# Rows for the gather in natural column order, with a stationary operand that takes every eighth column

## The chip, the cores and the metric

The kernel runs on one core of one Trainium2 chip. The metric is the device time of one launch in microseconds (us); lower is better.

## The reference

One step of a hybrid encoder trunk of depth 1, for 256 prompt rows and 64 sample rows (320 tokens of 1024 columns). A combined projection feeds chunked attention and a gated MLP; a layer norm gives the rows `x`. Then comes a mixture of experts, which is where the change lies: every token picks 8 of 64 SwiGLU experts, and the chosen tokens' rows are multiplied with that expert's weights.

```python
scores = sigmoid(h @ router_w)                  # h: 320 x 1024
...                                             # top 4 of 8 groups, then the top 8 experts of each token
def expert_block(args):
    tok_b, w_b, e = args
    xb = h[tok_b]                               # the gather: rows of the tokens that chose expert e
    a = xb @ exp_w1[e]                          # 1024 x 256
    g = xb @ exp_w3[e]
    return ((silu(a) * g) @ exp_w2[e]) * w_b[:, None]
routed = segment_sum(y_slots, slot_tok)
x = layer_norm(ALPHA * x + routed + shared)
x = x + sigmoid(x @ ple_w_gate) * (p @ ple_w_proj)
```

All is float32.

## The kernel before, in words

The program is written by hand as one instruction stream for each engine, joined by semaphores; each engine works its stream off in order, and TensorE (PE in the profile) takes its instructions in the order in which they are written.

**Stages.** Projection, attention and gated MLP come first (to about 255 us of the span), then the layer norm, the router and the shared expert (to about 313 us), then 16 expert steps of four experts each (to about 831 us), then the last norm and the gate.

**The gather as a matrix product.** The rows `x` of the 320 tokens lie in `xs` (128 partitions x 3 token tiles x 1024 columns). For the gather each float32 value is split in two float32r parts: the high part is a rounded copy, the low part is what is left. Both are kept in `xrows`, a view of the buffer `parts`. ScalarE (ACT) makes the three high parts (L744); GpSimd (POOL) makes the low part of tile 0 (L590), VectorE (DVE) those of tiles 1 and 2 (L1176). The low part of tile 2, which has only 64 rows, lies in the upper 64 partitions beside its high part, so that there are five pairs (part, tile). `pick` holds for each token row and each of 256 slots (four experts of 64) a one or a zero.

`gather(n, g)` (L1543) has, for two of the eight groups `k` of 128 columns, five matmuls that accumulate: stationary operand 128 x 128 from `xrows`, moving operand `pick[:, t, :]` with 256 columns. A step has four such calls, 40 matmuls; each call ends with a copy by ACT from PSUM to `xgT` (L753).

**The order of the columns.** The weights of an expert are loaded with eight consecutive rows of `exp_w1` on one partition (`e (p k) h -> e p (k h)`), so group `k` of the product must take columns k, k + 8, k + 16, ... of `x`. Before, the copies into `xrows` put the columns into that order: they read `xs` at every eighth column and write 128 neighbours. So the stationary operand at L1543 is contiguous.

**An expert step on PE**, in the order of its stream: the up products of two pairs of experts (L1578), two gathers for the next step, four transposes of the hidden rows (`turn_hidden`, L1587; its stationary operand is `hid[:, j, k::2]`, every second column), two more gathers, the table of slots (L1551), the down products (L1594), the scatter back to tokens (L1608). The first step differs: it waits for `pick_ready` and `xrows_ready`, makes two gathers, then waits for `pick_bf_ready` before the table of slots, and has the other two gathers between its first up products.

**Before the first step** DVE makes `pick` (L1157), the two low parts (L1176), the columns `attrs` of weights in bf16 (L1181, L1184) and `pick_bf` (L1157 again), in this order. ACT makes the high parts and after them copies the shared expert's output out of PSUM (L748), for which PE's products at L1559 wait from the fifth on. SyncE (SP) waits for `shared_added` and then for `xrows_ready` before it loads over `xs`.

Of the kernel before, what the change touches and what calls it, by code (L numbers as in the profile page):

```python
# [25 lines left out]
F32 = mybir.dt.float32  # L26
# [3 lines left out]
ALU = mybir.AluOpType  # L30
ACT = mybir.ActivationFunctionType
# [3 lines left out]
P = 128  # L35
ROWS = (128, 128, 64)
# [10 lines left out]
def trunk_step(nc, x_prompt, x_sample, cache_k, cache_v, p_prompt, p_sample, ln_in_g, ln_in_b, w_in,  # L47
# [5 lines left out]
    KD = D // P  # L53
# [24 lines left out]
    with ExitStack() as ctx:  # L78
        def sb(name, shape, dt=F32):
            return ctx.enter_context(nc.sbuf_tensor(name, shape, dt))  # L80

        def sem(name):
            return ctx.enter_context(nc.semaphore(name))
# [4 lines left out]
        xs = sb("xs", [P, 3, D])  # L88

        parts = sb("parts", [P, 2 * 3 * D], F32R)  # L90
        xT = parts[:, 0:2 * KD * TOK].rearrange("p (h k t) -> p h k t", h=2, k=KD)
        xrows = parts[:, :].rearrange("p (h t k c) -> p h t k c", h=2, t=3, k=KD)
        wr = sb("weight_ring", [P, 2, KD, CH])
        split = sb("split", [P, 4, 2, 4 * P], F32R)

# [26 lines left out]
        PS = ctx.enter_context(nc.psum_tensor("PS", [P, 8, 512], F32))  # L122
# [196 lines left out]
        xrows_high = sem("xrows_high")  # L319
        xrows_ready = sem("xrows_ready")  # L320
# [50 lines left out]
        def cols(t):  # L371
            return slice(P * t, P * t + ROWS[t])
# [140 lines left out]
        def _(pool):  # L513
# [70 lines left out]
            for tile in range(2):  # L584
                for half in range(2):
# [1 line left out]
                    low_half(wr[:, 1, 4 * half:4 * half + 4, P * tile:P * tile + P], split[:, 2 * tile + half, :, :], w_low)  # L587

            pool.wait_ge(xrows_high, 1)
            pool.tensor_tensor(xrows[:, 1, 0, :, :], xs[:, 0, :].rearrange("p (c k) -> p k c", k=KD),  # L590
                               xrows[:, 0, 0, :, :].bitcast(F32), ALU.subtract).then_inc(xrows_ready, 1)
            pool.memset(mean_w, 1.0 / D)
            pool.wait_ge(acc_scaled, 3)
            pool.wait_ge(shared_copied, KD)
# [21 lines left out]
        def _(act):  # L616
# [53 lines left out]
            for i in range(4 * (CHUNK_STEPS - FIRST_STEPS)):  # L670
# [6 lines left out]
                if i // 4 < 3:  # L677
                    t = i // 4
# [61 lines left out]

            act.wait_ge(half_used, 2 * SHARED_T + 8)
            for t in range(3):
                x = xs[0:ROWS[t], t, :].rearrange("p (c k) -> p k c", k=KD)
                nc.scalar.activation(xrows[0:ROWS[t], 0, t, :, :], x, ACT.Copy).then_inc(xrows_high, 1)  # L744

            for k in range(KD):
                act.wait_ge(shared_ps, k + 1)
# [117 lines left out]
        def _(dve):  # L865
# [212 lines left out]
            for t in range(3):  # L1078
                dve.wait_ge(out_ps, t + 1)
                b = (4, 6, 0)[t]  # L1080
                x = xs[0:ROWS[t], t, :]
# [89 lines left out]

            for t in range(1, 3):
                dve.wait_ge(xrows_high, t + 1)
                x = xs[0:ROWS[t], t, :].rearrange("p (c k) -> p k c", k=KD)
                low = xrows[0:P, 1, 1, :, :] if t == 1 else xrows[64:P, 0, 2, :, :]
                nc.vector.tensor_tensor(low, x, xrows[0:ROWS[t], 0, t, :, :].bitcast(F32), ALU.subtract).then_inc(xrows_ready, 1)  # L1176

            for i in range(3):
                for at, k in ((0, NE), (NE, 4)):
# [123 lines left out]
        def _(pe):  # L1303
# [21 lines left out]
            for c in range(2):  # L1325
                for j in range(JW):
                    ins = pe.transpose(PS[:, 6 + c, P * j:P * (j + 1)], ck[:, c, P * j:P * (j + 1)], ident[:, :])
# [32 lines left out]
            def query(h, t):  # L1360
                return qback[64 * (h % 2):64 * (h % 2) + 64, h // 2, cols(t)]

            def head(tile, h, c):
                return zt[64 * (h % 2):64 * (h % 2) + 64, tile + h // 2, c]
# [5 lines left out]
            for g in range(8):  # L1370
                ins = pe.transpose(PS[:, 6 + g // 4, P * (g % 4):P * (g % 4 + 1)], ws[:, g, :], ident[:, :])
# [7 lines left out]
            for h in range(HEADS):  # L1379
                par, i = h % 2, h // 2  # L1380
                ins = pe.matmul(PS[:, 2 * par + i // 2, 256 * (i % 2):256 * (i % 2) + 256],
                                query(h, 1), head(K0, h, slice(0, 2 * P)), start=True, stop=True)
# [12 lines left out]
            for h in range(HEADS):  # L1395
                ins = pe.matmul(PS[:, h % 2, P * (h // 2):P * (h // 2 + 1)],
                                query(h, 0), head(K0, h, slice(0, P)), start=True, stop=True)
# [3 lines left out]
            for w in range(2):  # L1401
                if w:
                    pe.wait_ge(score_ready, 4)
                for h in range(4 * w, 4 * w + 4):
                    par, i = h % 2, h // 2
                    for c, (key, n) in enumerate(((ckT[64 * par:64 * par + 64, i, :], 256), (head(K0, h, slice(256, TOK)), DH))):
                        ins = pe.matmul(PS[0:DH, 4 + 2 * par + i % 2, 256 * c:256 * c + n], query(h, 2), key,
                                        start=True, stop=True)
# [6 lines left out]
            for t in range(3):  # L1415
                n = ROWS[t]
                for g in range(8):
                    par = slice(64 * (g % 2), 64 * (g % 2) + 64)
                    ins = pe.matmul(PS[par, g // 2, cols(t)], vn[0:n, t, 64 * g:64 * g + 64], wsT[0:n, g, 0:n],
                                    start=True, stop=True)  # L1420
# [70 lines left out]
            for t in range(3):  # L1491
                for j in range(KD):
                    ins = pe.transpose(PS[0:ROWS[t], (4, 6, 0)[t] + j // 4, P * (j % 4):P * (j % 4 + 1)], woT[:, j, cols(t)], ident[:, :])
# [10 lines left out]
            for k in range(KD):  # L1504
                for wp, xp in ((0, 0), (0, 1), (1, 0)):
                    at = (wp * KD + k) * NE
                    ins = pe.matmul(PS[:, 6, 0:TOK], marks[:, at:at + P], xT[:, xp, k, :], start=(k == 0 and (wp, xp) == (0, 0)),
                                    stop=(k == KD - 1 and wp == 1))
# [11 lines left out]
            for t in range(3):  # L1520
                ins = pe.transpose(PS[0:ROWS[t], 7, NE * t:NE * (t + 1)], scoreT[0:NE, cols(t)], ident[0:NE, 0:NE])
# [10 lines left out]
            for t in range(3):  # L1532
                ins = pe.matmul(PS[:, 7, 3 * NE:4 * NE], onesb[0:ROWS[t], :], mask[0:ROWS[t], t, :], start=(t == 0), stop=(t == 2))
# [5 lines left out]
            def gather(n, g):  # L1539

                for k in range(2):
                    for part, t in ((0, 0), (1, 0), (0, 1), (1, 1), (0, 2)):
                        ins = pe.matmul(PS[:, g % 2, 256 * k:256 * k + 256], xrows[:, part, t, 2 * g + k, :],  # L1543
                                        pick[:, t, :], start=(t == 0 and part == 0), stop=(t == 2))
                ins.then_inc(gather_ps, 1)

# [22 lines left out]
            def expert_step(n, expert, first=False, last=False):  # L1569
# [27 lines left out]
                def gather_next(g):  # L1597
                    if g >= 2:
                        pe.wait_ge(gathered_ready, 4 * n + g + 3)
                    gather(n + 1, g)  # L1600
# [12 lines left out]
                if first:  # L1613

                    pe.wait_ge(shared_hid, 2)
                    pe.wait_ge(sw2_loaded, 16)
                    for k in range(KD):
                        if k >= 4:
                            pe.wait_ge(shared_copied, k - 3)
                        shared_down(k)  # L1620
                    pe.wait_ge(pick_ready, 3)
                    pe.wait_ge(xrows_ready, 3)
                    gather(0, 0)
                    gather(0, 1)
                    pe.wait_ge(pick_bf_ready, 3)
                    slot_table(0)
                    pe.wait_ge(shared_copied, KD)
                    for g in range(4):
                        pe.wait_ge(gathered_ready, g + 1)
                        up(0, range(2 * g, 2 * g + 2))  # L1630
                        if g < 2:
                            gather(0, g + 2)
                else:
                    pe.wait_ge(gathered_ready, 4 * n + 4)
                    pe.wait_ge(acc_added, KD * n - 1)
                    up(0, range(KD))
# [64 lines left out]
            for i in range(2):  # L1701
                ins = pe.matmul(PS[:, MEAN_BANK, 0:TOK], mean_w, part_sum[:, i, :], start=(i == 0), stop=(i == 1))
# [4 lines left out]
            for k in range(KD):  # L1707
                pe.wait_ge(squared, k + 1)
                ins = pe.matmul(PS[:, VAR_BANK, 0:TOK], mean_w, squares[:, k, :], start=(k == 0), stop=(k == KD - 1))
# [73 lines left out]
```

## Time and profile before

| what | value |
|---|---|
| time, median of 3 runs | 895.85 us (888.97 to 900.4) |
| the profiled execution's own time | 891.24 us |
| its span, from the first to the last instruction | 889.5 us |
| mean granted TensorE clock | 0.979 |
| PE busy | 830.3 us (93%) |
| DVE, ACT, POOL busy | 388.4, 265.9, 44.6 us |
| moved from and to HBM | 245.62 and 3.03 MB |

PE is a matmul's time in the array, PEld the loading of its stationary operand (LDWEIGHTS), which can run beside the matmul before it. Matmuls are pipelined: the listed time of one is longer than the distance from one to the next, so a rate is read from a run of several. A line such as L1543 is the line of the kernel that issued the instruction.

### The profile page before, as it was taken

Reading aid. Unit: us, or ns where it says so; the run is one execution under the profiler, and the core shown is the slowest. Engines: PE = TensorE matmul, PEld = TensorE weight load, DVE = VectorE, ACT = ScalarE, POOL = GpSimd, SP = SyncE. Lnnn points to the kernel's source line nnn. Section 1 sums busy time; section 2 is a strip of 40 time slices with the busy share of each in tenths; the row PEclk is TensorE's granted clock in tenths of the full one; section 3 lists DMA queues with packets and bytes.
Section 4 is the critical chain, followed back from the end, with each engine's and each line's share of the span. In section 5 each row is a group of like instructions: output and inputs, shape, how many; then the busy total and the mean of one; then the engine's idle time right before and its main releaser. Section 6 shows DMA issues by size and latency. Waiting matters only on the chain.

```text
span 889.5 us, 13632 instructions
## 1 busy us (share of the span) xinstructions
PE 830.3 (93%) x5015; PEld 573.9 (65%) x5015; DVE 388.4 (44%) x845; ACT 265.9 (30%) x499; POOL 44.6 (5%) x57
## 2 busy tenths in 40 slices
PE   4999899889989799999999999999999999979887
PEld 3899799879988545554654645555464464543577
DVE  7343575747468824224314413422431441340574
ACT  2244466733423412211211221221121022021453
POOL 3200100000002300000000000000000000000300
PEclk9999999989999999999999999999999999999999
DMA  9744424417790059999999999999999999995001
GB/s 306 200 163 160 157 97 141 160 49 280 293 381 6 1 198 424 380 389 384 426 384 383 424 387 386 424 381 386 384 424 389 381 424 387 385 421 195 1 1 60
DMA packets 66043, 249.03 MB, mean 280 GB/s; under 512 B 5856, under 2 KB 37040, under 8 KB 41440
## 3 DMA queue, kind: packets, MB, share of 16 engines
q1 hardware_dynamic: 64848, 244.70, 69.7%
q0 software_dynamic: 1152, 3.95, 1.6%
q8 instruction: 17, 0.28, 0.1%
q14 instruction: 10, 0.08, 0.0%
q10 hardware_dynamic: 16, 0.02, 0.0%
HBM read 245.62 MB, written 3.03 MB: 280 GB/s over the span
## 4 chain that ended last, share of the span: by engine, by line
PE 84%; DVE 8%; DMA 3%; ACT 2%; issue 2%; SPq 0%; ACTq 0%; DVEq 0%; PEldq 0%
PE PS L1578 25%; PE PS L1341 20%; PE PS L1594 13%; PE PS L1608 9%; PE PS L1543 9%; PE PS L1718 3%; DMA weight_ring<-in_w_in_dram 2%; DVE xs L905 1%; DMA weight_ring<-in_shared_w_dram 1%; PE PS L1587 1%; DVE xs L895 1%; DMA expert_ring<-in_ln_in_b_dram 1%; PE PS L1551 1%; DVE z L1181 1%; DVE parts L1176 1%
## 5 line engine op out<-in xcount | busy, mean ns | idle before, releaser
L1578 PE MATMUL PS<-expert_ring,z 128*64 128x512 f32 x1024 | 227.1, 601 | 6.5 <-issue 6.5
L1341 PE MATMUL PS<-parts,split 128*128 128x320 f32 x1344 | 201.8, 312 | 7.0 <-DVE parts L1060 3.3
L1341 PEld LDWEIGHTS PS<-parts,split 128*128 128x128 f32 x1344 | 199.9, 190 | 8.2 <-PEq L1483 3.5
L1578 PEld LDWEIGHTS PS<-expert_ring,z 128*64 128x64 f32 x1024 | 72.6, 138 | 147.8 <-issue 147.5
L1594 PE MATMUL PS<-expert_ring,z 128*64 128x512 f32 x512 | 113.7, 596 | 0.0
L931 DVE TENSOR_TENSOR split<-weight_ring,split 128x512 fp32r<-128x512 f32 x106 | 72.5, 692 | 92.6 <-ACT split L634 92.3
L1216 DVE TENSOR_TENSOR split<-PS,split 128x512 fp32r<-128x512 f32 x64 | 44.3, 692 | 142.9 <-ACT split L777 142.4
L634 ACT ACTIVATE split<-weight_ring 128x512 fp32r<-128x512 f32 x112 | 69.7, 630 | 116.2 <-PE PS L1341 98.5
L1203 DVE SCALAR_TENSOR_TENSOR z<-PS,z 128x256 f32<-128x256 f32 x32 | 15.5, 485 | 190.8 <-ACT z L768 190.8
L768 ACT ACTIVATE z<-PS 128x256 f32<-128x256 f32 x32 | 12.3, 384 | 284.7 <-PE PS L1578 284.7
L1543 PEld LDWEIGHTS PS<-marks,parts 128*128 128x128 f32 x640 | 78.7, 191 | 14.5 <-issue 14.3
L1543 PE MATMUL PS<-marks,parts 128*128 128x256 f32 x640 | 85.0, 287 | 0.0
L1608 PEld LDWEIGHTS PS<-marks,split 128*128 128x128 f32 x512 | 75.2, 188 | 14.0 <-issue 13.0
L1608 PE MATMUL PS<-marks,split 128*128 128x320 f32 x512 | 80.4, 314 | 0.0
L1594 PEld LDWEIGHTS PS<-expert_ring,z 128*64 128x64 f32 x512 | 34.6, 136 | 65.7 <-issue 65.4
L777 ACT ACTIVATE split<-PS 128x512 fp32r<-128x512 f32 x64 | 38.3, 598 | 80.6 <-PE PS L1594 80.6
L1220 DVE TENSOR_TENSOR z<-z,PS 128x320 f32<-128x320 f32 x128 | 54.3, 484 | 11.7 <-PE PS L1608 10.1
L753 ACT ACTIVATE z<-PS 128x512 f32<-128x512 f32 x64 | 38.2, 597 | 55.5 <-PE PS L1543 55.5
L1718 PE MATMUL PS<-parts,split 128*128 128x320 f32 x192 | 30.9, 322 | 3.5 <-ACT expert_ring L855 1.9
L1718 PEld LDWEIGHTS PS<-parts,split 128*128 128x128 f32 x192 | 29.7, 198 | 4.4 <-issue 4.2
L602 POOL TENSOR_TENSOR expert_ring<-z 128x320 f32<-128x320 f32 x1 | 0.9, 873 | 517.4 <-DVE z L1220 517.4
L1315 PE MATMUL PS<-ident 128*128 128x128 f32 x100 | 15.0, 321 | 11.2 <-DVE vareps L891 9.4
(232 smaller groups left out, 571.5 us busy)
## 6 DMA issues: line engine op xcount, KB each, us to landing
expert_ring<-in_exp_w_dram SPq DMA_DIRECT2D x192, 1024.0 KB, 10.0
weight_ring<-in_w_in_dram SPq DMA_DIRECT2D x36, 512.0 KB, 4.3
weight_ring<-in_w_out_dram SPq DMA_DIRECT2D x8, 512.0 KB, 4.5
expert_ring<-in_ple_w_gate_dram SPq DMA_DIRECT2D x2, 2048.0 KB, 10.3
weight_ring<-in_w_branch_a_dram SPq DMA_DIRECT2D x4, 512.0 KB, 3.4
weight_ring<-in_w_branch_b_dram SPq DMA_DIRECT2D x4, 512.0 KB, 4.6
weight_ring<-in_shared_w_dram SPq DMA_DIRECT2D x4, 512.0 KB, 8.2
xs<-in_x_prompt_dram SPq DMA_DIRECT2D x2, 512.0 KB, 4.2
```

What stands on the lines that cost most here:

```text
L634: nc.scalar.activation(split[:, 2 * (place % 2) + half, 0, :].rearrange("p (k n) -> p k n", k=4), raw, ACT.Copy)\
L753: nc.scalar.activation(xgT[:, 2 * g:2 * g + 2, :].rearrange("p k s -> p (k s)"), PS[:, g % 2, :], ACT.Copy)\
L777: nc.scalar.activation(ysplit[:, j, 0, 512 * half:512 * half + 512], PS[:, 5 + half, :], ACT.Copy)\
L931: nc.vector.tensor_tensor(parts[:, 1, :, :], raw, parts[:, 0, :, :].bitcast(F32), ALU.subtract).then_inc(w_low, 1)
L1216: nc.vector.tensor_tensor(ysplit[:, j, 1, c], PS[:, 5 + half, :], ysplit[:, j, 0, c].bitcast(F32), ALU.subtract).then_inc(y_low, 1)
L1220: nc.vector.tensor_tensor(accT[:, q, :], accT[:, q, :], PS[:, SCAT_BANK[q], 0:TOK], ALU.add)\
L1341: ins = pe.matmul(out, w[:, wp, :], xT[:, xp, k0 + k, :], start=(start and k == 0 and (wp, xp) == (0, 0)), stop=(stop and k == 3 and wp == 1))
L1543: ins = pe.matmul(PS[:, g % 2, 256 * k:256 * k + 256], xrows[:, part, t, 2 * g + k, :], pick[:, t, :], start=(t == 0 and part == 0), stop= ...
L1578: ins = pe.matmul(PS[c, 2 + j, :], xgT[:, k, P * j + 64 * e:P * j + 64 * e + 64], w13(j, e, k), start=(k == 0), stop=(k == KD - 1))
L1594: ins = pe.matmul(PS[c, 5 + half, :], hidT[:, j, k, c], w2(j, e, k, half), start=(k == 0), stop=(k == 1))
L1608: ins = pe.matmul(PS[:, SCAT_BANK[q], 0:TOK], ysplit[:, j, part, P * q:P * (q + 1)], scat[:, j, 0:TOK], start=(j == 0 and part == 0), stop ...
L1718: ins = pe.matmul(PS[:, tile % 2, 0:TOK], w[:, wp, :], xT[:, xp, k, :], start=(k == 0 and (wp, xp) == (0, 0)), stop=(k == KD - 1 and wp == 1))
```

## The change

`xrows` becomes a plain copy of the rows: the view has no group dimension, the copies and subtractions on ACT, POOL and DVE read and write neighbouring columns, and the gather's stationary operand is `xrows[:, part, t, 2 * g + k::8]`, 128 columns of four bytes that lie 32 bytes apart. The values, the number of instructions and all waits stay as they were.

```diff
-        xrows = parts[:, :].rearrange("p (h t k c) -> p h t k c", h=2, t=3, k=KD)
+        xrows = parts[:, :].rearrange("p (h t d) -> p h t d", h=2, t=3)
...
-            pool.tensor_tensor(xrows[:, 1, 0, :, :], xs[:, 0, :].rearrange("p (c k) -> p k c", k=KD),
-                               xrows[:, 0, 0, :, :].bitcast(F32), ALU.subtract).then_inc(xrows_ready, 1)
+            pool.tensor_tensor(xrows[:, 1, 0, :], xs[:, 0, :], xrows[:, 0, 0, :].bitcast(F32), ALU.subtract).then_inc(xrows_ready, 1)
...
-                x = xs[0:ROWS[t], t, :].rearrange("p (c k) -> p k c", k=KD)
-                nc.scalar.activation(xrows[0:ROWS[t], 0, t, :, :], x, ACT.Copy).then_inc(xrows_high, 1)
+                nc.scalar.activation(xrows[0:ROWS[t], 0, t, :], xs[0:ROWS[t], t, :], ACT.Copy).then_inc(xrows_high, 1)
...
-                x = xs[0:ROWS[t], t, :].rearrange("p (c k) -> p k c", k=KD)
-                low = xrows[0:P, 1, 1, :, :] if t == 1 else xrows[64:P, 0, 2, :, :]
-                nc.vector.tensor_tensor(low, x, xrows[0:ROWS[t], 0, t, :, :].bitcast(F32), ALU.subtract).then_inc(xrows_ready, 1)
+                low = xrows[0:P, 1, 1, :] if t == 1 else xrows[64:P, 0, 2, :]
+                nc.vector.tensor_tensor(low, xs[0:ROWS[t], t, :], xrows[0:ROWS[t], 0, t, :].bitcast(F32), ALU.subtract).then_inc(xrows_ready, 1)
...
-                        ins = pe.matmul(PS[:, g % 2, 256 * k:256 * k + 256], xrows[:, part, t, 2 * g + k, :],
+                        ins = pe.matmul(PS[:, g % 2, 256 * k:256 * k + 256], xrows[:, part, t, 2 * g + k::KD],
                                         pick[:, t, :], start=(t == 0 and part == 0), stop=(t == 2))
```

## Rows read from the trace of the kernel before

**Rows 1.** The page: busy time by engine, and the last chain by line.

```profile
PE 830.3 (93%) x5015; PEld 573.9 (65%) x5015; DVE 388.4 (44%) x845; ACT 265.9 (30%) x499; POOL 44.6 (5%) x57
...
PE PS L1578 25%; PE PS L1341 20%; PE PS L1594 13%; PE PS L1608 9%; PE PS L1543 9%; PE PS L1718 3%; DMA weight_ring<-in_w_in_dram 2%; DVE xs L905 1%; DMA weight_ring<-in_shared_w_dram 1%; PE PS L1587 1%; DVE xs L895 1%; DMA expert_ring<-in_ln_in_b_dram 1%; PE PS L1551 1%; DVE z L1181 1%; DVE parts L1176 1%
```

**Rows 2.** The last chain, a projection run and one expert step: start us, us, what.

```profile
113.15 56.52 PE PS L1341 x384
...
458.67 2.59 PE PS L1543 x20
461.25 0.48 PE PS L1587 x4
461.74 2.39 PE PS L1543 x20
464.53 7.04 PE PS L1594 x32
471.56 4.96 PE PS L1608 x32
476.52 13.88 PE PS L1578 x64
```

**Rows 3.** One step as a window: busy by engine, PEclk, DMA share, GB/s.

```profile
444.78:476.52 31.74, 31.74 (x181) 17.11 (x182) 10.27 (x26) 6.04 (x11) 0.00 (x0) 1.00 0.96 396
```

**Rows 4.** Groups by line and shape, the gather's loads: busy us, mean ns | idle.

```profile
L1543 PEld LDWEIGHTS PS<-marks,parts 128*128 128x128 f32 x640 | 78.7, 191 | 14.5 <-issue 14.3
```

**Rows 5.** The same view, other loads of the stationary operand.

```profile
L1578 PEld LDWEIGHTS PS<-expert_ring,z 128*64 128x64 f32 x1024 | 72.6, 138 | 147.8 <-issue 147.5
...
L1587 PEld LDWEIGHTS PS<-ident,z 128*128 128x128 f32 x64 | 8.9, 208 | 0.1
...
L1493 PEld LDWEIGHTS PS<-ident,z 128*128 128x128 f32 x16 | 1.7, 140 | 2.1 <-ACT z L723 2.1
...
L1357 PEld LDWEIGHTS PS<-ident,z 128*64 128x64 f32 x12 | 1.2, 111 | 0.9 <-DVE expert_ring L959 0.7 <-DVE expert_ring L976 0.2
```

**Rows 6.** Timeline of weight loads: start us, us from first to last, what.

```profile
272.06 0.57 PEld L1307 LDWEIGHTS PS<-ident,xs 64*128 64x128 f32 x8 [0.34 <-DVE xs L905]
...
460.98 0.56 PEld L1587 LDWEIGHTS PS<-ident,z 128*128 128x128 f32 x4
```

**Rows 7.** Groups by line and shape on ACT and DVE.

```profile
L931 DVE TENSOR_TENSOR split<-weight_ring,split 128x512 fp32r<-128x512 f32 x106 | 72.5, 692 | 92.6 <-ACT split L634 92.3
...
L744 ACT ACTIVATE parts<-xs 128x1024 fp32r<-128x1024 f32 x2 | 4.0, 2076 | 5.2 <-PE PS L1341 5.2
...
L716 ACT ACTIVATE parts<-z 128x320 fp32r<-128x320 f32 x8 | 3.0, 453 | 0.0
...
L1176 DVE TENSOR_TENSOR parts<-xs,parts 128x1024 fp32r<-128x1024 f32 x1 | 2.8, 2756 | 1.8 <-ACT parts L744 1.8
...
L1176 DVE TENSOR_TENSOR parts<-xs,parts 64x1024 fp32r<-64x1024 f32 x1 | 2.0, 2003 | 0.0
...
L1034 DVE TENSOR_TENSOR parts<-z,parts 128x1280 fp32r<-128x1280 f32 x1 | 1.5, 1493 | 1.3 <-ACT parts L694 1.3
...
L694 ACT ACTIVATE parts<-z 128x1280 fp32r<-128x1280 f32 x1 | 1.3, 1271 | 0.5 <-DVE z L1032 0.5
```

**Rows 8.** The last chain just before the first expert step.

```profile
294.32 4.06 ACT parts L744 x2
...
301.19 2.00 DVE parts L1176
...
312.69 0.59 PE PS L1551 x6
```

**Rows 9.** Timeline of the same stretch, work beside the chain.

```profile
295.57 1.07 DVE L1157 TENSOR_TENSOR marks<-z 128x256 fp32r<-128x256 f32 x3
...
296.47 2.89 POOL L590 TENSOR_TENSOR parts<-xs,parts 128x1024 fp32r<-128x1024 f32 x1 [7.94 <-ACT parts L744]
...
304.86 2.78 PE L1543 MATMUL PS<-marks,parts 128*128 128x256 f32 x20
```

## Prediction

> **What bounds the kernel now.** I read the page first: PE is busy for 93% of the span, and the last chain lies on PE lines for 84% of it, the gather (L1543) for 9% [rows 1]. Then I followed the chain through one expert step. It is PE work without a hole: 2.59 + 0.48 + 2.39 us of gather, transposes and gather, the small slot table, 7.04 of down products, 4.96 of scatter, 13.88 of up products [rows 2]. The window of a step says the same: 31.74 us long, PE busy for 31.74 of them at a granted clock of 1.00, which is 2.4 GHz, with DVE at 10.27 and ACT at 6.04 [rows 3]. The transfers are the second limit, at 0.96 of their time, so a step could hardly be shorter, but a longer one leaves them room. Whatever is added to a gather matmul in a step is therefore added to the time.
>
> Next the distance between two gather matmuls. Twenty of them, with 256 moving columns, take 2.39 us in the chain, 120 ns each; the projection's 384, with 320, take 56.52, 147 ns each [rows 2]. The 64 columns more cost 27 ns, 0.42 a column, one in each cycle of 2.4 GHz. So 256 columns take 107 ns, and 13 ns are handover. The load runs beside the matmul before it. The trace lists 191 ns for the load of 128 columns [rows 4] and 138 for the up products' load of 64 [rows 5]: 53 ns for 64 columns, 0.83 ns a column, hence 106 ns for 128 and a fixed 85 ns that overlaps. So the load is hidden, but with hardly anything to spare (106 against 107). That is the point on which the change turns.
>
> **Part 1: copies before the first step (a gain).** The copies on ACT, POOL and DVE stay the same in number, and read neighbours now. On ACT 320 contiguous columns take 453 ns and 1280 take 1271 [rows 7]: 0.85 ns a column and 180 fixed, so 1.05 us for 1024, where 2.08 is spent now. On DVE 512 take 692 and 1280 take 1493 [rows 7]: 1.04 ns a column and 158 fixed, so 1.23 us, where 2.76 and 2.00 are spent. The chain runs through two copies on ACT from 294.32 on, both subtractions on DVE to 303.19, and on over DVE's `attrs` and `pick_bf` to the slot table on PE at 312.69 [rows 8]. After the change ACT ends its second copy at 294.32 + 2.10 = 296.42; DVE is held by `pick` until 296.64 [rows 9], so its subtractions end at 296.66 + 2 x 1.23 = 299.1. The third copy (done at 297.5) comes in time. The gain is 303.19 - 299.1 = 4.1 us, and DVE's own list stays the latest. POOL's subtraction now runs from 296.47 to 299.36 [rows 9], long before the first gather at 304.86, so it is free either way; if it slows DVE's first subtraction beside it (2.76 against 2.00 now), the gain is 3.3. ACT is free 3.1 us earlier for the shared expert's copies, for which PE's L1559 waits, so the first gather comes forward as well. SP's wait for `xrows_ready` is behind its wait for `shared_added`, which falls later, so no load moves.
>
> **Part 2: the strided load (a loss).** 640 loads [rows 4] read four bytes every 32. No row shows PE reading its stationary operand so, and the bounds are these. From below: the matmul still has 256 columns to stream, so the distance can't go under 107 ns; a gain would be 13 ns at most, and nothing in the rows speaks for it, so 120 is the floor that I use. From above: the time grows with the bytes spanned and never levels off.
>
> The nearest row on PE is L1587: its stationary operand takes every second column, 8 bytes apart. Its load is listed with 208 ns against 140 for the contiguous transposes of L1493, the same shape and type [rows 5]. Four of them take 0.48 us, 120 ns each, with half the moving columns of a gather [rows 2]. Contiguous loads of 128 columns follow each other every (0.57 - 0.14) / 7 = 61 ns at most [rows 6]. So a step of two columns makes a load about twice as long, and here the load sets the distance: the array does not read strided weights for free.
>
> The nearest rows with this very step of 32 bytes, in this buffer, are the copies: ACT (2076 - 180) / 1024 = 1.85 ns a column, DVE (2003 - 158) / 1024 = 1.80 [rows 7]. Two engines with different contiguous paces (0.85 and 1.04) come to the same strided one, which looks like a limit of the memory and not of the engine. L1587 fits: 120 ns for 128 columns is 0.94 a column at 8 bytes, half of that. I take the pace of the copies: 128 x 1.80 to 1.85 = 230 to 237 ns for a load, and 0 to 13 ns of handover, 230 to 250 in all; middle 240, which is also twice L1587's distance.
>
> The Trainium skill ("SBUF — State Buffer", in the section "Door 1: The DMA port swizzle") speaks against the change: it says that SBUF is read in 16-byte lines, that an access on a new line each time pays a penalty, and that at least two hits on a line are needed for full speed. By it each of the 128 columns here pays, but L1587, with two hits on a line, would be at full speed; its 208 against 140 ns says that it is not, and the measurement decides.
>
> So the distance grows by 240 - 120 = 120 ns. Of the 640 matmuls the first 20 lie in PE's wait for DVE before the slot table: they start at 304.86 and the table at 312.69 [rows 8, 9], and 20 x 0.24 = 4.8 us fit also after the chain has moved forward by 4.1. The other 620 are exposed: 620 x 0.120 = 74.4 us, 4.8 us in each full step. The first load of a run is no exception: it already delays the first run by some 0.2 us (2.59 against 2.39) [rows 2]. Nobody else suffers: ACT's copy after each ten matmuls has more time, the next step's up products come 12 us after the last gather, and the transfers fall to about 0.83 of their time.
>
> **Sum.** 891.24 (the profiled execution: span 889.5 and 1.7 around it) - 4.1 + 74.4 = 961.5 us. The median of the runs shown is 4.6 above that execution, within the spread of the runs.
>
> **Rivals.**
> *Columns alone count* (the other side). The load takes 0.83 ns a column whatever the step, since this type is read at half the transposes' pace anyway ((140 - 111) / 64 = 0.45 ns a column [rows 5]), and the gap to the next read is already paid for. It decides up to a distance of 120 ns, that is 0.94 ns a column. Then only part 1 is left: 891.24 - 4.1 = 887.1. For it: L1587 too comes to 120 ns and no more. Against it: the copies' 1.8 ns at this step. The Trainium skill ("TensorE: Matmul & The Clock Gate", section "LDWEIGHTS (loading the stationary operand)") gives the load as columns divided by 1.2, in ns, with no word on stride: 107 ns here. The contiguous rows agree with it; L1587 does not.
> *A fixed surcharge.* What L1587 pays, 208 - 140 = 68 ns, is added once to the gather's 106: 174 ns, up to 187 with handover. Then 620 x (54 to 67) = 33 to 42 us, 921 to 929. For it: the same engine. Against it: half the step.
> *No levelling off.* The cost goes with the bytes spanned, 0.45 x 8 = 3.6 ns a column, 464 ns a load: 620 x 0.344 = 213 us, 1100. For it: doubling the step doubled L1587's load. Against it: both copies level off at 1.8.
>
> **How the numbers follow.** The pace of the copies gets 0.74, columns alone 0.10, the surcharge 0.08, no levelling off 0.08. The first alone gives 955 to 968 (230 to 250 ns); with 0.98 ns a column for L1587 by its listed length (0.45 + 68 / 128), doubled, and 13 of handover it is 265 ns and 977, and the slowest run lies 9 above the profiled one: 986. The range takes in the surcharge too, from 918, and leaves out the two ends. A measurement of this kernel can tell about 2% from no change, 18 us. Slower 0.90; within 2% 0.09 (columns alone); faster 0.01.
>
> **What the changed profile would show.** L1543's loads listed with 310 to 335 ns instead of 191; twenty gathers in some 4.8 us instead of 2.39; a step of 36.5 us, still all PE; L1543 at 16% of the chain; the copies of L744 near 1.05 us, L1176 near 1.23, the slot table some 4 us earlier; transfers at 0.83. If L1543's loads stay at 191 and the step at 31.74, columns alone count and I am wrong in part 2. If the loads are long but the step is not, the load has more cover than I read.

## The result, and the profile after

The changed kernel takes 968.55 us (median of 3 runs, 967.91 to 968.61), the kernel before 895.85. The ratio is 1.0825, with a 95% interval of 1.0774 to 1.0876: slower by some 73 us. The profiled execution took 968.61 us with a span of 966.9, that is 77.4 more than the span before. Most line numbers are one to three lower than before; the gather is L1540 now.

The page of the changed kernel, busy time and last chain by line:

```profile
PE 912.6 (94%) x5015; PEld 655.5 (68%) x5015; DVE 387.6 (40%) x845; ACT 263.2 (27%) x499; POOL 44.1 (5%) x57
...
PE PS L1575 23%; PE PS L1338 17%; PE PS L1540 16%; PE PS L1591 12%; PE PS L1605 8%; PE PS L1715 2%; DMA weight_ring<-in_w_in_dram 2%; DVE xs L903 1%; DMA weight_ring<-in_shared_w_dram 1%; PE PS L1584 1%; DVE xs L893 1%; DMA expert_ring<-in_ln_in_b_dram 1%; PE PS L1548 1%; SPq L463 1%; DVE z L1155 1%
```

The number of PE instructions is the same, its busy time is 82 us more, and the gather has gone from 9% to 16% of the chain [rows 1]. One expert step in the last chain (start us, us, what):

```profile
444.40 5.13 PE PS L1540 x20
449.52 0.49 PE PS L1584 x4
450.02 4.79 PE PS L1540 x20
454.81 0.41 PE PS L1548 x6
455.21 7.04 PE PS L1591 x32
462.25 4.96 PE PS L1605 x32
467.21 13.88 PE PS L1575 x64
```

Against [rows 2] nothing but the gather has moved: 5.13 for 2.59 and 4.79 for 2.39. The same step as a window (length, then busy time by engine, granted clock, share and rate of the transfers):

```profile
444.40:481.10 36.70, 36.70 (x179) 22.07 (x179) 10.27 (x26) 6.04 (x11) 0.00 (x0) 1.00 0.84 344
```

36.70 us for 31.74 [rows 3], PE still busy throughout, at the same granted clock; the transfers have room now (0.84 for 0.96). Groups by line and shape of the changed kernel:

```profile
L1540 PEld LDWEIGHTS PS<-marks,parts 128*128 128x128 f32 x640 | 157.8, 339 | 14.7 <-issue 14.6
...
L742 ACT ACTIVATE parts<-xs 128x1024 fp32r<-128x1024 f32 x2 | 2.0, 1050 | 5.2 <-PE PS L1338 5.2
L1173 DVE TENSOR_TENSOR parts<-xs,parts 64x1024 fp32r<-64x1024 f32 x1 | 1.2, 1218 | 0.0
L1173 DVE TENSOR_TENSOR parts<-xs,parts 128x1024 fp32r<-128x1024 f32 x1 | 1.2, 1212 | 0.0
```

A strided load is listed with 339 ns for 191 [rows 4]; the copies take half of what they took [rows 7]. But the copies gained less than they saved. The last chain before the first step:

```profile
298.18 3.12 DVE marks L1155 x3
301.31 1.14 DVE parts L1173
...
302.47 1.22 DVE parts L1173
...
306.10 0.63 DVE z L1178 x6
...
306.75 5.88 DVE z L1155 x3
...
312.67 0.60 PE PS L1548 x6
```

and from the timeline of the same stretch:

```profile
296.86 2.95 ACT L742 ACTIVATE parts<-xs 128x1024 fp32r<-128x1024 f32 x3 [5.18 <-PE PS L1338]
...
298.00 2.35 POOL L590 TENSOR_TENSOR parts<-xs,parts 128x1024 fp32r<-128x1024 f32 x1 [6.92 <-ACT parts L742]
...
305.98 5.11 PE L1540 MATMUL PS<-marks,parts 128*128 128x256 f32 x20
...
307.00 4.33 POOL L594 TENSOR_TENSOR z<-z,weight_ring 128x1920 f32<-128x1920 f32 x1 [6.51 <-ACT z L746]
...
311.29 2.05 POOL L597 TENSOR_TENSOR z<-z 128x320 f32<-128x320 f32 x2
```

From the first copy to the slot table it is 312.67 - 296.86 = 15.8 us; before it was 312.69 - 294.32 = 18.4 [rows 8]. The two makings of the pick matrices have become longer, 3.12 for 1.07 [rows 9] (3.20 by the timeline) and 5.88 for `pick_bf`, where the chain of the kernel before has 2.30. Work of POOL runs beside both: L590 beside the first, L594 and L597 beside the second.

The 77.4 us of the two spans add up so: 2.5 before the first copy (where the two programs do not differ), -2.6 from there to the slot table, 7.6 in the first step (from the slot table to the second step's up products: 357.12 - 312.67, where it was 349.56 - 312.69), 14 further steps with 36.70 - 31.74 = 4.96 each, 69.4; that is 76.9, and 0.5 is left for the end.

**How the runs are compared.** The start of the first copy lies between 294.3 and 303.7 us in the twelve traces of this study, whatever is edited behind it. The granted TensorE clock differs with it: its mean over the first 294 us is 0.96 in the four traces where that copy starts by 295.2, 0.95 where it starts between 296.9 and 300.6, and 0.94 where it starts later. One kernel's times spread over some 10 us too; that this is the reason is likely, but only one execution of each kernel has a trace. So beside the ratios I give two stretches of each trace: from the first copy to the slot table, and from the first copy to the end of the span.

| kernel | ratio to before, 95% interval | first copy to slot table, us | first copy to the end, us |
|---|---|---|---|
| before | 1 | 18.4 | 595.2 |
| changed | 1.0825, 1.0774 to 1.0876 | 15.8 | 670.0 |
| copies_only | 0.9973, 0.9942 to 1.0004 | 15.8 | 593.9 |
| strided_only | 1.0875, 1.0812 to 1.0939 | 18.4 | 672.7 |
| pool_later | 0.9930, 0.9900 to 0.9960 | 13.2 | 588.4 |
| copies_only_pool_later | 0.9914, 0.9881 to 0.9948 | 11.8 | 587.2 |
| natural_weights | 1.0311, 1.0249 to 1.0372 | 15.8 | 618.0 |
| pairs | 1.0006, 0.9975 to 1.0038 | 15.8 | 594.8 |
| pairs_pool_later | 0.9891, 0.9860 to 0.9922 | 11.8 | 588.2 |

An interval that contains 1 (copies_only, pairs) means that the time can't be told from that of the kernel before.

### The profile page after: what moved, and what is told of

Read it like the earlier page. It is cut to its first block, busy times and chain, and to the rows that moved or that the text cites. A ratio compares the mean times of both kernels' runs of the same rounds, so it can differ in the third digit from the quotient of the medians.

```text
span 966.9 us, 13632 instructions
## 1 busy us (share of the span) xinstructions
PE 912.6 (94%) x5015; PEld 655.5 (68%) x5015; DVE 387.6 (40%) x845; ACT 263.2 (27%) x499; POOL 44.1 (5%) x57
## 4 chain that ended last, share of the span: by engine, by line
PE 85%; DVE 7%; DMA 3%; issue 2%; ACT 1%; SPq 1%; ACTq 0%; DVEq 0%; PEldq 0%
PE PS L1575 23%; PE PS L1338 17%; PE PS L1540 16%; PE PS L1591 12%; PE PS L1605 8%; PE PS L1715 2%; DMA weight_ring<-in_w_in_dram 2%; DVE xs L903 1%; DMA weight_ring<-in_shared_w_dram 1%; PE PS L1584 1%; DVE xs L893 1%; DMA expert_ring<-in_ln_in_b_dram 1%; PE PS L1548 1%; SPq L463 1%; DVE z L1155 1%
## 5 line engine op out<-in xcount | busy, mean ns | idle before, releaser
L1540 PEld LDWEIGHTS PS<-marks,parts 128*128 128x128 f32 x640 | 157.8, 339 | 14.7 <-issue 14.6
L1540 PE MATMUL PS<-marks,parts 128*128 128x256 f32 x640 | 163.8, 411 | 0.0
L1217 DVE TENSOR_TENSOR z<-z,PS 128x320 f32<-128x320 f32 x128 | 54.3, 483 | 11.8 <-PE PS L1605 10.2
```

The lines of the kernel that those rows point to most:

```text
L1217: nc.vector.tensor_tensor(accT[:, q, :], accT[:, q, :], PS[:, SCAT_BANK[q], 0:TOK], ALU.add)\
```

## The experiments

My theory after the result: the load of the stationary operand runs beside the matmul before it and only the longer of the two counts; at a step of 32 bytes the load takes some 240 ns and becomes the longer one. The copies gain little because DVE stands still while POOL works. The rivals are named with each run.

### The two parts apart: copies_only and strided_only

```diff
# copies_only: the changed kernel, with
-    xrows[:, part, t, 2 * g + k::KD]
+    xrows[:, part, t, P * (2 * g + k):P * (2 * g + k + 1)]
# strided_only: the kernel before, with xflat = parts[:, :].rearrange("p (h t d) -> p h t d", h=2, t=3) and
-    xrows[:, part, t, 2 * g + k, :]
+    xflat[:, part, t, 2 * g + k::KD]
```

> The copies of the change alone: rows in natural order, but the gather takes 128 neighbouring columns (128 k and on), so the expert inputs hold their columns in another order than the weights. By my theory the steps stay at 31.74 us with 120 ns between gather matmuls. For the copies there are two readings. By the prediction the stretch from the first copy on ACT to the slot table falls from 18.4 us to 14.3 (4.1 gained, time about 0.45% lower). The changed kernel's trace shows 15.8 instead, and says that DVE stands still while POOL's own tensor work runs; by that the stretch is 15.8 here as well, 2.6 gained, 0.3%. Rival: the loss of the change has a part in the copies or in the layout, and this kernel is slower than the kernel before.

> The strided load alone: the copies stay as before the change (columns already grouped), and the gather still takes every eighth column of them, so it takes other columns than the weights want. Theory (the load of the stationary operand sets the distance): loads listed with about 338 ns, 241 to 245 ns between gather matmuls, twenty in 4.8 us, a step of 36.7 us, time 620 x 0.121 to 0.125 = 75 to 78 us above the kernel before, about 967 to 971. Rival (part of the changed kernel's loss comes from the new layout and not from the step): less than 70 us above the kernel before.

The copies alone: 893.55 us, 0.9973 of the kernel before (0.9942 to 1.0004), so no gain is shown in the time itself; loads at 192 ns; 15.8 us from the first copy to the slot table, the figure of the changed kernel and not the 14.3 of the prediction. The load alone: 976.63 us, ratio 1.0875, loads and steps as in the changed kernel:

```profile
L1544 PEld LDWEIGHTS PS<-marks,parts 128*128 128x128 f32 x640 | 157.8, 339 | 14.3 <-issue 14.3
```

From the first copy to the end it is 672.7 - 595.2 = 77.5 us above the kernel before, the copies alone 1.3 below it, and the changed kernel 74.8 above. The parts add up to 76.2, within 1.4 us, and the whole loss is the load. The rival that the layout itself costs something has fallen.

### What sets the length of a strided load: steps_1_2_3_4 and steps_6_8_16_32

```diff
-    ins = pe.matmul(PS[:, g % 2, 256 * k:256 * k + 256], xrows[:, part, t, 2 * g + k, :], pick[:, t, :], ...)
+    a = 5 * k + 2 * t + part
+    if g == 0:
+        ins = pe.matmul(o, parts[:, a:a + 128:1], pick[:, t, :], ...)
+    elif g == 1:
+        ins = pe.matmul(o, parts[:, a:a + 255:2], pick[:, t, :], ...)
...
```

> The kernel before, where the four gathers of a step take their stationary operand at a step of 1, 2, 3 and 4 columns (4, 8, 12, 16 bytes), each on a line of its own; what they gather is no longer the rows that the weights want. Theory (the pace of the memory, levelling off): a load takes about 1.88 ns for each 16 bytes that it touches, so 128 columns cost 60, 120, 180 and 241 ns; the distance between matmuls is 120, 120, 180, 241 ns, the listed loads about 191, 210, 280, 338. Rival 1 (a surcharge for any step): the same distance for 2, 3 and 4. Rival 2 (a surcharge only once the step reaches 16 bytes): 120 for 1, 2 and 3, then 241.

> As the kernel with steps 1 to 4, but with 6, 8, 16 and 32 columns (24, 32, 64, 128 bytes). Theory: from 16 bytes on every column costs one read of its own, so all four show the distance of step 8, 241 to 245 ns. Rival 1 (cost by bytes spanned): it goes on growing, with 16 at some 480 ns and 32 near 960. Rival 2 (banks): one of the powers of two stands out, for instance 32 twice as slow as 8, while 6 is faster.

These two kernels and the next one (wide) were run once each, and only distances inside their traces are read.

Groups by line of the first kernel; L1545, L1547, L1549 and L1551 are steps of 1, 2, 3 and 4 columns:

```profile
L1551 PEld LDWEIGHTS PS<-marks,parts 128*128 128x128 f32 x160 | 38.8, 329 | 0.8 <-issue 0.8
...
L1549 PEld LDWEIGHTS PS<-marks,parts 128*128 128x128 f32 x160 | 29.4, 262 | 1.3 <-issue 1.3
...
L1547 PEld LDWEIGHTS PS<-marks,parts 128*128 128x128 f32 x160 | 20.5, 197 | 0.0
L1545 PEld LDWEIGHTS PS<-marks,parts 128*128 128x128 f32 x160 | 20.0, 188 | 12.3 <-issue 12.2
```

and one step of its last chain, ten matmuls of each:

```profile
468.00 1.39 PE PS L1545 x10
469.39 1.21 PE PS L1547 x10
...
471.09 1.75 PE PS L1549 x10
472.84 2.34 PE PS L1551 x10
```

Ten matmuls take 1.21 us at a step of 2, 1.75 at 3 and 2.34 at 4: 121, 175 and 234 ns each. (The 1.39 of step 1 holds the first load of the run, which nothing hides.) The same two views of the kernel with steps of 6, 8, 16 and 32 on L1545, L1547, L1549 and L1551:

```profile
L1547 PEld LDWEIGHTS PS<-marks,parts 128*128 128x128 f32 x160 | 40.1, 338 | 0.0
...
L1545 PEld LDWEIGHTS PS<-marks,parts 128*128 128x128 f32 x160 | 37.6, 320 | 12.2 <-issue 12.2
L1551 PEld LDWEIGHTS PS<-marks,parts 128*128 128x128 f32 x160 | 37.4, 318 | 0.8 <-issue 0.8
L1549 PEld LDWEIGHTS PS<-marks,parts 128*128 128x128 f32 x160 | 36.7, 314 | 1.5 <-issue 1.5
```

```profile
445.74 2.42 PE PS L1547 x10
...
448.64 2.22 PE PS L1549 x10
450.86 2.24 PE PS L1551 x10
```

222 and 224 ns at 64 and 128 bytes, 242 at 32. So from 8 to 16 bytes the time rises by 54 and 59 ns with each further column of step, and then it levels off: 234 ns for 128 columns is 1.83 ns a column, the pace that ACT showed for the copies. The cost by bytes spanned has fallen (it asked for 480 and 960), and so have both surcharges (step 3 lies halfway between 2 and 4). The Trainium skill ("SBUF — State Buffer", section "Door 1: The DMA port swizzle") says that SBUF has 16-byte lines and that each access that crosses to a new line pays a penalty. The rows agree: counted so, 128 columns touch 64, 96 and 128 lines at steps of 2, 3 and 4 and never more than 128, and at 1.83 ns a line that is 117, 176 and 234 ns, where 121 (the matmul's own distance), 175 and 234 were measured. That 32 bytes cost 18 to 20 ns more than 64 and 128 was not expected; the cause stays open, and the rival that one power of two stands out is in this small form not excluded.

### Does the load hide under a longer matmul: wide

```diff
-    xrows[:, part, t, 2 * g + k, :], pick[:, t, :]
+    m = pick[:, t, :].unsqueeze(1).to_broadcast([P, 2, 256])
+    xrows[:, part, t, 2 * g + k, :], m          # g = 0 and 2, L1546
+    xflat[:, part, t, 2 * g + k::KD], m         # g = 1 and 3, L1548
```

> The kernel before, where every gather matmul streams 512 columns (the pick matrix twice) instead of 256; gathers 0 and 2 load contiguous columns, 1 and 3 every eighth column, on lines of their own; the sums in PSUM are not the gathered rows. Theory (the load runs beside the matmul before it, and only the longer of the two counts): 512 columns take 213 ns and 13 of handover, 226 ns contiguous; strided 241 to 250, so the step costs 15 to 25 ns here where it costs 121 with 256 columns. Rival (the strided load does not overlap, or slows the matmul by taking its reads): the strided lines are again 120 ns above the contiguous ones, about 350.

One step of its last chain:

```profile
451.33 2.53 PE PS L1546 x10
453.86 2.46 PE PS L1548 x10
...
456.78 2.32 PE PS L1546 x10
459.10 2.44 PE PS L1548 x10
```

In the second pair 232 ns contiguous (226 were expected) and 244 strided: with 512 moving columns the same load costs 12 ns, with 256 it costs 120. The load runs beside the matmul, and the rival that it takes reads from it has fallen.

### Why the copies gained only 2.6 us: pool_later and copies_only_pool_later

```diff
# on POOL, before its sum of the shared expert's output
     pool.wait_ge(shared_copied, KD)
+    pool.wait_ge(pick_bf_ready, 3)
```

> The kernel before, with one wait more: POOL adds the shared expert's output only after DVE has made the last pick_bf. Theory (DVE stands still while POOL's tensor work runs): the third group of six casts, 4.71 us before, falls to about 0.63 like the first two, the slot table comes about 4.1 us earlier after the first copy (14.3 us instead of 18.4), POOL's sum moves behind it and delays nobody; time about 0.45% lower. Rival (the third group is long by itself, or DVE has no conflict with POOL): 4.7 us for it again, the stretch stays 18.4, no change. If the sum itself is late for DVE's next wait, the first step gets longer and the gain is lost there.

> The copies of the change alone (gather of 128 neighbouring columns, as in the kernel with the copies only) and POOL's shared sum after DVE's last pick_bf. Theory: with DVE free of POOL's sum, the contiguous copies show their gain as predicted: from the first copy on ACT to the slot table 18.4 - 4.1 (POOL) - 4.1 (copies) + 2.0 (POOL's low part beside DVE's pick, which stays) = about 12.2 us; time about 0.7% below the kernel before. Rival: the stretch ends on PE instead, whose shared products and twenty gathers before the table end not before 12 us, and the gain is cut there.

In the kernel before, the third group of casts took 4.70 us where the first two took 0.61, and POOL's sum lay on it; both from its timeline:

```profile
305.60 4.70 DVE L1181 CAST z<-z 128x64 bf16<-128x64 f32 x6
305.88 4.32 POOL L595 TENSOR_TENSOR z<-z,weight_ring 128x1920 f32<-128x1920 f32 x1 [6.38 <-ACT z L748]
...
310.34 2.29 DVE L1157 TENSOR_TENSOR z<-z 128x256 bf16<-128x256 f32 x3
```

With the sum moved (timeline of pool_later):

```profile
314.97 0.61 DVE L1182 CAST z<-z 128x64 bf16<-128x64 f32 x6
315.62 1.09 DVE L1158 TENSOR_TENSOR z<-z 128x256 bf16<-128x256 f32 x3
316.84 0.56 PE L1552 MATMUL PS<-z 128*128 128x10 bf16 x6
316.88 4.28 POOL L596 TENSOR_TENSOR z<-z,weight_ring 128x1920 f32<-128x1920 f32 x1 [8.01 <-DVE z L1158]
```

0.61 us, and `pick_bf` falls from 2.29 to 1.09 as well, since POOL's last additions no longer lie on it. The slot table comes 13.2 us after the first copy, 5.2 earlier, which is more than the 4.1 expected; the time is 0.9930 of the kernel before (0.9900 to 0.9960). So it is shown that these casts and compares of DVE wait for POOL's tensor work, nearly for its whole length (the casts for 4.1 of 4.32 us), and that the instruction hit is whichever DVE has reached: the casts here, `pick_bf` in the changed kernel. The Trainium skill ("SBUF — State Buffer", section "A bandwidth-pool intuition that's wrong") says that GpSimd and a two-port operation of VectorE can't run together and that one blocks the other fully. The rows agree with the blocking; whether these casts and compares are two-port operations, no run shows.

To the end of the span pool_later gains 6.8 us, 1.6 more than in the stretch. Nearly all of the difference lies in the first step: from the slot table to the second step's up products it takes 35.4 us for 36.9. In the kernel before, PE stands idle for 5.04 us in front of the slot table, and its next eight up products take 3.33 us at a mean granted clock of 0.56, near the lower level (1.2 GHz). In pool_later PE does not stand idle there, and the same eight take 1.87 us at 1.00 (2.4 GHz). The two as windows, pool_later second:

```profile
313.28:316.61 3.33, 3.33 (x9) 0.76 (x9) 0.47 (x4) 0.00 (x0) 0.00 (x0) 0.56 0.84 334
```

```profile
317.40:319.27 1.87, 1.87 (x10) 0.49 (x9) 0.47 (x4) 0.23 (x1) 1.87 (x1) 1.00 0.00 0
```

In pool_later the chain already reaches the slot table through ACT's three copies and PE's products and gathers, no longer through DVE's list. With the contiguous copies on top the stretch is 11.8 us, and there the rival was right: the chain goes

```profile
300.75 8.88 PE PS L1557 x32
309.63 2.39 PE PS L1541 x20
312.02 0.41 PE PS L1549 x6
```

through PE's shared products, twenty gathers and the table, one behind the other. Of the 2.6 us that the copies gain alone, 13.2 - 11.8 = 1.4 are left.

### Natural rows without the stride: natural_weights and pairs

Both load the up weights in another order, so that natural rows fit a shorter step.

```diff
# the changed kernel, with the same for exp_w3
# natural_weights: gather of 128 neighbours
-    w1_v = exp_w1[0].rearrange("e (p k) h -> e p (k h)", k=KD)
+    w1_v = exp_w1[0].rearrange("e (k p) h -> e p k h", k=KD)
# pairs: gather of every second column
+    w1_v = exp_w1[0].rearrange("e (a p b) h -> e p a (b h)", a=4, b=2)
-    xrows[:, part, t, 2 * g + k::KD]
+    xrows[:, part, t, 256 * g + k:256 * g + 256:2]
```

> The changed kernel's natural rows, with a contiguous gather, made right by loading the up weights in natural row order too: each partition gets eight pieces of 1 KB instead of one of 8 KB. Theory A (pieces of 1 KB move as fast): gather matmuls 120 ns apart, steps of 31.74 us, time about 0.3% below the kernel before. Theory B (they move at the 306 GB/s that the first slice of the page shows for the projection's 1 KB pieces): a step moves 8.4 MB at 306 and 4.2 MB at 424 GB/s, 37.3 us, PE waits for weights, and the time is about 84 us above the kernel before, no better than the strided load.

> The changed kernel's natural rows, made right in a third way: group 2 a + b of the product takes columns 256 a + 2 p + b, so the stationary operand goes by every second column (8 bytes), and the up weights come in four pieces of 2 KB to a partition. The run with steps 1 to 4 showed 121 ns for a step of two, the same as contiguous, so the gather should stay at 2.4 us for twenty. Theory A (2 KB pieces move at 396 GB/s or more): steps of 31.74 us, the copies' 2.6 us gained, time about 0.3% below the kernel before. Theory B (2 KB lies between the 347 GB/s of full load with 1 KB and the 412 with 8 KB, about 380): 12.6 MB take 33.1 us, PE waits for weights in the later steps, about 20 us above the kernel before.

> The kernel of the pairs with POOL's shared sum after DVE's last pick_bf. If 2 KB pieces are fast enough, the stretch before the first step is 11.8 us as in the kernel with the copies only and the later sum, 6.6 below the kernel before, time about 0.7% lower, and this would be the fastest right version; if the transfers bind, the gain of the stretch vanishes in the first steps, because the weights come at the same time as before, and the time equals that of the pairs alone.

natural_weights takes 921.39 us, ratio 1.0311. Its gather is at 120 ns again, but PE waits for weights. From its waits, and the window of one late step:

```profile
PE PS L1575 <- DMA expert_ring<-in_exp_w_dram: 25.1, 12, 2.4
```

```profile
500.00:531.74 31.74, 29.66 (x168) 15.88 (x168) 9.95 (x26) 5.66 (x10) 0.00 (x0) 1.00 1.08 369
```

The transfers are full (share 1.08) at 369 GB/s where the kernel before moved 396 at a share of 0.96 [rows 3]; PE is idle for 2.1 us of that window, and the waits come to 25.1 us in all. Theory B had the mechanism right and the size too large by a factor of three (84 us expected, 921.39 - 896.45 = 25 lost), since the transfers move 369 GB/s and not 306.

pairs moves pieces of 2 KB. The window of one of its steps:

```profile
600.00:631.74 31.74, 31.74 (x180) 17.11 (x179) 10.22 (x27) 6.04 (x11) 0.00 (x0) 1.00 1.04 396
```

The transfers have a share of 1.04 and still bring 396 GB/s; PE does not wait. The gather takes 2.60 and 2.41 us for twenty. Theory A held, but the 2.6 us of the stretch don't show in the time: ratio 1.0006 (0.9975 to 1.0038), and 0.4 us less from the first copy to the end. The trace has the other 2.2 us. The first step takes 1.2 more (38.1 us from the slot table to the second step's up products, for 36.9): after PE's wait of 3.86 us for DVE its first up products and ten gathers, 5.9 us in all, run at a granted clock of 0.50 and 0.57, where in the kernel before the clock is back at 1.00 after 3.3 us. Fourteen steps of 31.78 us for 31.74 take 0.5 more, and the last step 0.4. With POOL's sum moved it is 885.54 us, 0.9891 (0.9860 to 0.9922), the lowest ratio of the study; its trace has 7.0 us less from the first copy to the end, 0.8%, of which pool_later without any change of layout has 6.8.

## Why the prediction was right

**The bound.** That a step is PE work without a hole, so that each added nanosecond of a gather matmul counts, held: the step grew by 4.96 us, of which the two gathers are 4.94.

**The length of the load.** The step on which all hung was to price a load never seen (32 bytes apart on PE) by the copies with the same step on other engines. It held: 230 to 250 ns were expected, middle 240; the twenty matmuls take 4.79 us, 240 each, and with the exposed first load 5.13. That the middle itself was met is in part luck: the load costs 234 ns at 16 bytes and 222 to 224 at 64 and 128, and why it costs 242 at 32 is open. The listed 339 ns lie 4 above the 310 to 335 that I gave. L1587 as a check held too: twice its 120 ns. The steps runs show why the copies were the right measure: the time rises up to a step of 16 bytes and levels off there.

**The count.** 620 exposed matmuls: 7.6 us in the first step and 69.4 in the others are 77.0 us, 124 ns each, where 120 and 74.4 were forecast. (0.3 of the 7.6 is no gather: the first eight up products take 3.61 us for 3.33, at a granted clock of 0.50 for 0.56.) The first twenty were hidden, as forecast: they run from 305.98 to 311.09, and DVE released the table only at 312.63.

**The copies: right in kind, wrong in size.** The operations take what was worked out (1.05 and 1.21 us, where 1.05 and 1.23 were expected), but the gain was 2.6 us and not 4.1. The step that failed is "POOL's subtraction now runs from 296.47 to 299.36 ... so it is free either way", with 3.3 us as the worst case, and the picture of DVE's list as a sum of its own durations. POOL's subtraction waits for ACT's first copy, and with that copy shorter it starts 1.1 us after the copy's start instead of 2.2, so its 2.35 us fell on `pick`; the sums at L594 and L597 fell on `pick_bf`. DVE's list is stretched by what POOL does at that moment: `pick` by 2.1 us, which was not there before, and `pick_bf` by 4.8, where before it was 4.1 on the casts and 1.2 on `pick_bf`. 2.1 - 0.5 is, within 0.1, the 1.5 us that the forecast is off. The row was there to be read: 4.71 us for casts that take 0.63 elsewhere in the same chain.

**The sum.** 961.5 was forecast and 968.55 measured, just above the 955 to 968 that the pace of the copies gave by itself. Of the 7 us, 2.6 come from the longer gather and that first step, 1.5 from the copies, 2.5 from the stretch before the first copy, which the change does not touch, and 0.5 from the end.

**The rivals.** Columns alone: fallen, 121 ns at a step of 2 and 234 at 4. The fixed surcharge and the cost without levelling off: both fallen by the steps. The Trainium skill's figure for a load ("TensorE: Matmul & The Clock Gate", section "LDWEIGHTS (loading the stationary operand)"), columns divided by 1.2 (107 ns for 128), fits the gather's contiguous loads (106 ns, worked out) and not the strided ones; nor does it fit the contiguous transposes, at 61 ns or less [rows 6], which the prediction passed over when it said that the contiguous rows agree.

## What to carry to other kernels

A stationary operand's load is free only as long as it is shorter than the matmul beside it: compare the two before giving it a step, and look for rows of another engine with the same step in the same buffer to price it (here 1.80 and 1.85 ns a column on DVE and ACT, 1.87 to 1.89 on PE). Order that is paid for once in a copy before a loop is cheaper than order paid for at each use, here 2.6 us at most against 77; where the order could be had with a step of 8 bytes, it cost the loop next to nothing (31.78 us a step for 31.74). An instruction that takes several times longer than its twins may be waiting for another engine's work: look for what runs above it before shortening anything around it.

## What the runs showed of the hardware that I had not expected

- A load of 128 float32r columns at a step of 32 bytes takes 242 ns, at 64 and 128 bytes 222 and 224, at 24 bytes a listed 320 ns against 338.
- Up weights, two thirds of a step's bytes, in pieces of 1, 2 and 8 KB: 369 GB/s at a full share (1.08), 396 at 1.04, and 396 at 0.96 of the transfers' time.
- The strided load does not follow the granted TensorE clock: in the changed kernel's first step ten gathers take 2.61 us at 0.60 and 2.60 at 1.00; in pairs, with a step of 8 bytes, 2.28 at 0.57 and 1.40 at 1.00.
- DVE's compares and casts took 2.1 and 4.1 us longer under one tensor instruction of POOL; moving POOL's sums behind DVE's list gained 0.7% of the whole time, a quarter of it because PE no longer stood idle and kept its clock.
